# State stores of a hybrid decoder layer: issued between the weight loads instead of behind the last one

## What was changed

The two state stores are cut into eight parts each, one per group `g` (128 partitions x 2 KB, 256 KB). One part is issued behind each of the 16 loads from `STATES_BEHIND` on, the load that ends the third `up` slab; prompt and sample states alternate. The two stores of conv rows follow behind load `ROWS_BEHIND`, 16 loads on. The store of the pooling rows and the two of the feed-forward histories go behind the load that ends the second of the four `down` slabs. The prompt's feed-forward history, formerly 15 stores of 2 to 15 partitions, is one store. Only `y` is issued behind the last load.

```diff
 FFN_ROWS_BEHIND = LOAD_OF[LAST["slab", SLAB_OF["out", 0]]] + 3
-
-
-ROWS, _row = [], 0
-for _n in (*range(2, 16), 9):
-    ROWS.append(slice(_row, _row + _n))
-    _row += _n
+STATES_BEHIND = LOAD_OF[LAST["slab", SLAB_OF["up", 2]]]
+ROWS_BEHIND = STATES_BEHIND + 2 * G
+FFN_BEHIND = LOAD_OF[LAST["slab", SLAB_OF["down", 1]]]
...
-        rows_stored = [sem(f"rows_stored{i}") for i in range(len(ROWS))]
...
                 if n == FFN_ROWS_BEHIND:
                     sp.wait_ge(branch_added, 4 * len(BATCHES))
                     sp.dma_start(ffn_in, A["ffn_rows"]).then_inc(ffn_loaded, 16)
-            sp.wait_ge(st_read, G)
-            sp.dma_start(O["ssm_p"], ssm_out).then_inc(stored, 16)
-            sp.wait_ge(ty_ready, G)
-            sp.dma_start(O["ssm_s"], state).then_inc(stored, 16)
-            sp.wait_ge(rows_saved, len(SPLIT_SLABS))
-            sp.wait_ge(c_conv, 2)
-            sp.dma_start(O["conv_p"], conv_p).then_inc(stored, 16)
-            sp.dma_start(O["conv_s"], conv_s).then_inc(stored, 16)
-            sp.wait_ge(pool_saved, 1)
-            sp.dma_start(O["pool"], pool_out).then_inc(stored, 16)
-            sp.wait_ge(fconv, UP_SLABS)
-            for rows, signal in zip(ROWS, rows_stored):
-                sp.dma_start(O["ffn_p"][rows], ffn_p[rows]).then_inc(signal, 16)
-            sp.dma_start(O["ffn_s"], ffn_s).then_inc(stored, 16)
+                g, which = divmod(n - STATES_BEHIND, 2)
+                if 0 <= g < G and which == 0:
+                    sp.wait_ge(st_read, g + 1)
+                    sp.dma_start(O["ssm_p"][:, g], ssm_out[:, g]).then_inc(stored, 16)
+                elif 0 <= g < G:
+                    sp.wait_ge(ty_ready, g + 1)
+                    sp.dma_start(O["ssm_s"][:, g], state[:, g]).then_inc(stored, 16)
+                if n == ROWS_BEHIND:
+                    sp.wait_ge(rows_saved, len(SPLIT_SLABS))
+                    sp.wait_ge(c_conv, 2)
+                    sp.dma_start(O["conv_p"], conv_p).then_inc(stored, 16)
+                    sp.dma_start(O["conv_s"], conv_s).then_inc(stored, 16)
+                if n == FFN_BEHIND:
+                    sp.wait_ge(pool_saved, 1)
+                    sp.dma_start(O["pool"], pool_out).then_inc(stored, 16)
+                    sp.wait_ge(fconv, UP_SLABS)
+                    sp.dma_start(O["ffn_p"], ffn_p).then_inc(stored, 16)
+                    sp.dma_start(O["ffn_s"], ffn_s).then_inc(stored, 16)
             sp.wait_ge(ln_dve, 4)
             sp.wait_ge(ln_pool, 2)
             sp.dma_start(O["y"], res).then_inc(stored, 16)
-            sp.wait_ge(stored, 7 * 16)
-            for signal in rows_stored:
-                sp.wait_ge(signal, 16)
+            sp.wait_ge(stored, (2 * G + 6) * 16)
```

## The program it belongs to

```python
proj = x @ w_in                                   # z | xBC | dt | pool input | gate logits
xbc, new_conv = causal_dwconv(xbc, s_conv, conv_w, conv_b)
y, new_ssm = ssd_scan(xs, dt, a, bm, cm, s_ssm)   # chunked scan, recurrent state
y_a = gated_rmsnorm(y + d_skip * xs, z, norm_w) @ w_br
y_b, new_pool = pool_mix(pool_in, s_pool, start_pos, w_pool, pool_scale)
mix = (g_a * y_a + g_b * y_b) @ w_out
x1 = layer_norm(ALPHA * x + mix, ln1_g, ln1_b)
h, new_ffn = causal_dwconv(x1 @ w_up, s_ffn, fconv_w, fconv_b)   # 2048 -> 2 * 5504, width 3
x2 = layer_norm(ALPHA * x1 + (silu(hg) * hv) @ w_down, ln2_g, ln2_b)
return x2, new_ssm, new_conv, new_pool, new_ffn
```

## The kernel as it stood

| what | value |
| --- | --- |
| time, median of 3 | 999.56 us (998.17 to 999.65) |
| profiled execution, slowest core | span 1000.4 us |
| spans of the 8 cores | 997.3 to 1000.4 us |
| TensorE matmuls | 845.2 us busy, 84% of the span |
| DMA | 335.84 MB, mean 336 GB/s; read 329.90 MB, written 5.06 MB |
| queue q1 (all loads and stores) | 98.2% of 16 engines' span |
| chain that ended last | PE 59%, DMA 36%, DVE 3% |

### Profiler output for the unedited kernel

How to read it: one execution, slowest core, us unless ns; L and a number is a source line. 1 busy time by engine, 2 the same in 40 slices (tenths; PEclk the granted TensorE clock), 3 DMA queues, 4 the chain that set the end, 5 groups by cost and what they waited for, 6 DMA issues and landing times.

```text
span 1000.4 us, 13628 instructions; the slowest of 8 cores (997.3 to 1000.4 us)
## 1 busy us (share of the span) xinstructions
PE 845.2 (84%) x5638; PEld 445.2 (45%) x5638; DVE 294.0 (29%) x593; ACT 241.7 (24%) x378; POOL 285.2 (29%) x440
## 2 busy tenths in 40 slices
PE   7899999999999999999989765766677667759674
PEld 5667666666666666666653211221122122212111
DVE  3651545454544154545444130000000000000012
ACT  3233444344424253445331011000000000000000
POOL 1326252625352425252502011222222222300001
PEclk8999999999999999999999988899988999888798
DMA  8999999999999999999999999999999999999998
GB/s 269 333 342 332 330 341 341 334 336 331 343 334 334 344 335 338 338 338 340 330 323 343 335 338 351 337 344 343 340 343 332 340 347 337 344 343 341 338 339 307
DMA packets 35389, 335.84 MB, mean 336 GB/s; under 512 B 4032, under 2 KB 5120, under 8 KB 6400
## 3 DMA queue, kind: packets, MB, share of 16 engines
q1 hardware_dynamic: 35040, 333.92, 98.2%
q10 hardware_dynamic: 288, 1.06, 0.4%
HBM read 329.90 MB, written 5.06 MB: 335 GB/s over the span
## 4 chain that ended last, share of the span: by engine, by line
PE 59%; DMA 36%; DVE 3%; SPq 1%; issue 1%; ACT 0%; DVEq 0%; ACTq 0%
PE acc L742 30%; DMA w_more<-in_weights 26%; DMA w_raw<-in_weights 10%; PE grp L753 8%; PE grp L754 7%; PE grp L755 7%; PE turned L774 2%; PE ssd L861 1%; PE ssd L831 1%; PE ssd L851 1%; DVE x L1144 1%; PE ssd L798 0%; SPq L646 0%; DVE w_low L1058 0%; DVE dt_steps L1088 0%
## 5 line engine op out<-in xcount | busy, mean ns | idle before, releaser
L753 PE MATMUL grp<-x_pack,w_high 128*128 128x258 f32 x640 | 186.3, 291 | 0.0
L754 PE MATMUL grp<-x_pack,w_high 128*128 128x258 f32 x640 | 182.4, 285 | 0.0
L755 PE MATMUL grp<-x_pack,w_low 128*128 128x258 f32 x640 | 180.5, 282 | 0.0
L1387 POOL TENSOR_TENSOR w_low<-w_raw,w_high 128x384 fp32r<-128x384 f32 x81 | 108.8, 1351 | 232.4 <-ACT w_high L909 232.4
L742 PE MATMUL acc<-w_raw,x 128*36 128x512 f32 (+1 forms) x480 | 120.8, 651 | 50.7 <-DMA w_raw<-in_weights 46.5
L742 PE MATMUL acc<-w_raw,x_back 128*50 128x512 f32 x704 | 163.2, 598 | 0.0
L753 PEld LDWEIGHTS grp<-x_pack,w_high 128*128 128x128 f32 x640 | 120.8, 189 | 27.6 <-issue 24.6
L755 PEld LDWEIGHTS grp<-x_pack,w_low 128*128 128x128 f32 x640 | 122.6, 192 | 0.0
L754 PEld LDWEIGHTS grp<-x_pack,w_high 128*128 128x128 f32 x640 | 121.7, 190 | 0.0
L909 ACT ACTIVATE w_high<-w_raw 128x1024 fp32r<-128x1024 f32 x81 | 85.4, 1066 | 134.6 <-PE grp L755 86.8
L1058 DVE TENSOR_TENSOR w_low<-w_raw,w_high 128x640 fp32r<-128x640 f32 x81 | 75.1, 937 | 92.9 <-ACT w_high L909 92.1
(11 more groups left out here) (215 smaller groups left out, 787.2 us busy)
## 6 DMA issues: line engine op xcount, KB each, us to landing
w_raw<-in_weights SPq DMA_DIRECT2D x190, 1024.0 KB, 13.4
w_raw<-in_weights SPq DMA_DIRECT2D x15, 4096.0 KB, 28.3
w_more<-in_weights SPq DMA_DIRECT2D x10, 4096.0 KB, 27.9
w_raw<-in_weights SPq DMA_DIRECT2D x3, 2816.0 KB, 27.4
w_raw<-in_weights SPq DMA_DIRECT2D x3, 2048.0 KB, 22.3
w_more<-in_weights SPq DMA_DIRECT2D x2, 2048.0 KB, 24.9
state_s<-in_state SPq DMA_DIRECT2D x1, 2048.0 KB, 17.3
out_ssm_p<-state_p SPq DMA_DIRECT2D x1, 2048.0 KB, 32.7
```

Of the source, the lines that this page charges most:

```text
L753: pe.matmul(out, whi[:, SPLITS[s] % HIGHS, c], x_pack[:, k, 0, :], start=first, stop=False)
L754: pe.matmul(out, whi[:, SPLITS[s] % HIGHS, c], x_pack[:, k, 1, :], start=False, stop=False)
L755: ins = pe.matmul(out, wlo[:, place_of(s), c], x_pack[:, k, 0, :], start=False, stop=last)
L1387: pool.tensor_tensor(wlo[:, place_of(s), part], raw[:, place_of(s), part], whi[:, SPLITS[s] % HIGHS, part].bitcast(F32), ALU.subtract).the ...
```

## Forecast, written ahead of the run

The prediction took the weight stream to bound the kernel: 999.6 us plus about 8 for 3.2 MB of stores put ahead of the last load, with an unchanged tail, gave 1007.5 us, range 1002 to 1012.

## Measured

The edit cost 2.1% of the run time.

| | before | after |
| --- | --- | --- |
| time, median | 999.42 us (998.17 to 999.65, 4 runs) | 1021.37 us |
| ratio, 95% interval | | 1.0213 [1.0197, 1.0230] |
| spans of the 8 cores in the profile | 997.3 to 1000.4 us | 1012.6 to 1019.5 us |
| q1, share of 16 engines' span | 98.2% | 96.9% |

The change makes the kernel 21.9 us slower. The forecast had the direction, but its 1007.5 us and its range of 1002 to 1012 us are far off: only 8 of the 22 us were foreseen.

What follows compares the result with a forecast made beforehand.

Steps and rivals of the forecast that it cites:

- The weight stream sets the time, and TensorE's spare time can't give the bytes back: From 700 to 950 us the load queue, at 340 GB/s and 99.6% busy, is the limit; TensorE recovers none of the delay.
- The load that the forecast took for the last one: At the end of the kernel before: load issued at 958.2 us, landed at 986.5, said to start the 13.9 us tail.
- Only the 3.2 MB of stores that moved after the last landing are displaced, so the other 1.6 MB had been paid for already: At the end: 3.2 MB of stores under the tail move ahead of the last load and delay its landing by their bytes.
- The stores run at the stream's 340 GB/s, or at 415: Ahead of the last load, 3.2 MB take 9.4 us at the stream's 340 GB/s or 7.7 at the end's 415.
- The 16 pieces cost nothing on the path: Among the loads, the cut state stores add no time, since loads are issued far ahead of landing, the last by 28.3 us.
- If stores use capacity that the loads leave idle, 998.5 us: Opposite case: the last load keeps its time, last loads and y land about 1 us earlier; 998.5 us, faster 5%.

## Afterwards

### Why the forecast had the direction right and the size wrong

**The main cause.** The kernel is bound by its weight stream, and the change puts 4.77 MB of stores (5.06 MB written, less 0.29 MB of y) ahead of the last weight load that had been issued behind it. There they had run under the last matmuls and the layer norm and cost nothing measurable: with the two state stores (4.19 MB) taken out of the kernel before, the time stayed at 999.7 us against 999.5. Ahead of the last load they delay it. In the slowest core the last load landed at 1007.6 us instead of 987.0, and the time rose by 21.9 us. With only the two state stores of the kernel before put forward, from behind the last four loads to ahead of them, the kernel took 13.8 us more: the order relative to the last load makes most of the cost.

**How the 21.9 us are made up.** The kernel after without its state stores took 1002.2 us: 2.6 us are the conv rows, the pooling rows and the histories. The state stores are the other 19 us. Their bytes alone, 4.19 MB at the 341 GB/s at which the loads run, are 12.3 us; two reads of 2 MB in 16 KB rows, at the places of two such stores, cost 12.7 us, and the two stores 18.8. The remaining 6 us are the price of writing between reads. The two kernels of this comparison ran on different chips, each against its own kernel before.

**Step by step.**

- *The weight stream sets the time, and TensorE's spare time can't give the bytes back.* Right: nothing of the delay was won back. The tail behind the last landing stayed nearly as it was, 9.8 us to y's issue before and 9.5 after. The load that the forecast took for the last one (28.3 us to land) is the last but one; the last landed 0.5 us behind it, which changes nothing in the argument.
- *Only the 3.2 MB of stores that moved after the last landing are displaced, so the other 1.6 MB had been paid for already.* This is the first step that failed. Some stores had moved before the last load landed, at 415 GB/s in the mixed stretch, and the forecast left them out, as if they had taken their time from the loads. Taking all 4.19 MB of state stores away from the end did not shorten the kernel (ratio 0.9997 [0.9986, 1.0008]), so they had no price there beyond 1.4 us. To be charged were all 4.77 MB: 14 us at 341 GB/s in place of 8 to 9. The Trainium skill says in DMA: Bandwidth & Descriptors, section Queues, rings and completion order, that a DMA is split over up to 16 engines, each of which takes its descriptors in order, and that a later DMA can complete ahead of an earlier one; the trace agrees in so far as engines stand idle before the last load is complete (52.1% busy from 995 to 1008 us in the kernel after, with the last landing at 1007.6). Stores behind the last load could use such engines; after the change none stood there.
- *The stores run at the stream's 340 GB/s, or at 415.* This is the second. In the middle the stores pulled the whole queue down. With two stores of 2 MB there it moved 316 to 321 GB/s in the 30 us that held the first one, in all eight cores; with two reads of the same shape 337 to 349. In all, the writes cost some 6 us more than the reads. In core 0 the first of these stores first raised the rate to 397 GB/s for four microseconds; then it fell to 203 for five. The 415 GB/s came from the end of the kernel before, from 980 to 986.5 us, where the last loads gave way to the stores: by the sizes of the packets the stores moved 253 of the 423 GB/s from 982 to 985 us. It is the rate of that stretch and no price for a store among loads. With the state stores moved to just ahead of the last four loads, all of their 13.8 us is 3.3 us for each MB, against 4.5 in the middle (21.4 less 2.6, for 4.19 MB) and 3.0 for reads there.
- *The 16 pieces cost nothing on the path.* Right, though it looked for a while like the culprit. Whole stores of 2 MB took 1020.9 us, pieces of 16 partitions with 16 KB each 1020.1, and the 2 KB rows of the change 1021.4.
- *If stores use capacity that the loads leave idle, 998.5 us.* In the middle they don't. From 587 to 950 us the queues of the kernel before moved 341 to 342 GB/s, and with stores there, stores included, 336 to 338 (pieces with 2 KB rows), 337 to 339 (whole) and 338 to 340 (pieces with 16 KB rows). One part of this way was right: with no stores in front of it, y's store landed 1 us sooner, 2.1 us after its issue against 3.1.

**What it was not.** TensorE's granted clock in this stage is lower after the change on one die. But it does not go with the loss of rate. In the windows of the kernel after from 700 to 820 us, core 0 and then core 4 (us of the stretch, busy times of the engines, then granted clock, DMA share and GB/s):

```profile
700.00:820.00 120.00, 79.55 (x410) 22.25 (x408) 4.56 (x17) 7.74 (x18) 27.33 (x78) 0.86 1.00 331
...
700.00:820.00 120.00, 92.82 (x442) 25.97 (x438) 4.86 (x18) 7.74 (x18) 28.91 (x84) 0.75 1.00 336
```

Core 4 has the lower clock (0.75 against 0.86) and its queue moves more (336 against 331 GB/s).

**What stays open.** Why a write between reads costs half as much again as its bytes, and why its packets slow down after the first few microseconds. The eight cores run the same program and write at about the same time, so these runs can't tell a price within one core's engines from one in the memory that the cores share; making the cores write at different times was not tried. The Trainium skill states in HBM Reference, section Specifications (TRN2), that two cores share a domain, some 358 GB/s for each, and nothing measured here contradicts that: from 820 to 950 us of the kernel before, the loads alone run at 339 to 342 GB/s in every core. Also open are the 5 us by which the state stores are dearer in the middle (18.8 us) than ahead of the last four loads (13.8 us, measured on the other chip), and the 2.5 us by which the kernel with only the prompt's state in the middle (1014.3 us) lies above the 1011.8 us halfway between the kernels without and with the state stores; about half of it is that the slowest core lay further from the others.

### What to carry to other kernels

Where a stream of loads bounds the kernel, the end is the place for stores: behind the last load they run under the last computation, ahead of it every byte is added to the time. The last computation must be long enough to hold them. Here it only just was: the second state store landed at 993.4 us and the sample's feed-forward history at 998.8, in a span that ends at 1000.4. Moving stores forward should pay only if the trace shows idle DMA engines ahead of the last load, or shows the end waiting for a store; no run here tried such a case. Cost a store among loads by a stretch in which both run, not by the stream's rate and not by the rate at the end, and read GB/s rather than the busy share.

### What the runs showed of the hardware

- Writes in a saturated read stream lower its rate at an unchanged busy share: 4.19 MB cost 18.8 us (4.5 us for each MB), 12.7 us as reads in 16 KB rows (3.0). The 30 us with the first 2 MB in them moved 316 to 321 GB/s with writes and 337 to 349 with reads.
- A write of 2 MB begins fast and then slows down: the queue of core 0 moved 397 GB/s from 620 to 624 us and 203 from 624 to 629, with a busy share of 0.97 and 1.03. At the end of the kernel before, stores and last loads together moved 415 GB/s for 6.5 us.
- Store size and row length made no difference that can be measured: 2 stores of 2 MB 1020.9 us, 16 of 256 KB in 16 KB rows 1020.1, 16 of 256 KB in 2 KB rows 1021.4.
- Short rows were dear as reads: 16 reads of 256 KB in 2 KB rows gave a ratio of 1.0243 [1.0214, 1.0271], two of 2 MB in 16 KB rows 1.0148 [1.0133, 1.0164]. A packet of 2 KB took 143 to 172 ns in the mean where nearly all of them were reads, and 84 to 85 ns where nearly all were writes.
